# The scan's two pairs of head tiles run half a slot apart in eight steps, with the next slot's products beside the levels and fewer throwaway matmuls

### What is the reference?

```python
def rwkv_scan(S0, r, decay, kk, a, k, v, reverse, emit):
    """S_t = S_{t-1} diag(w_t) - (S_{t-1} kk_t)(kk_t*a_t)^T + v_t k_t^T ;  y_t = S_t r_t."""
    ...
    def step(S, inp):
        r_t, w_t, kk_t, b_t, k_t, v_t = inp
        sa = jnp.einsum('bhij,bhj->bhi', S, kk_t)
        S = S * w_t[:, :, None, :] - sa[..., None] * b_t[:, :, None, :] + v_t[..., None] * k_t[:, :, None, :]
        if emit:
            return S, jnp.einsum('bhij,bhj->bhi', S, r_t)
        return S, None
...
s_cf, s_cb, y_c = rwkv_bidir(feats_c, s0, s0, not is_last)
_, _, y_x = rwkv_bidir(feats_x, s_cf, s_cb, True)
```

### What was edited?

The two pairs are now APART = 4 steps apart, in slots of eight steps instead of nine. The step of its own for a slot's products is gone: the products of the next slot are made in step 4 of the present one, masked in steps 4 and 5, and the transposes stand in step 6. `a_t` and `guess` get two buffers; the PSUM banks are dealt anew, with one pair of banks (C) shared by both pairs for products and transposes. VectorE's masks are cut into `ab_mask` and `kr_mask`. Two throwaway matmuls stand where four stood, and none after the last level. The loop has 112 steps instead of 118. Lines that only rename banks or buffers are left out.

```diff
-    P_BANK, S_BANK = HP, HP + HP // 2
+
+    A_BANK, B_BANK, C_BANK, S_BANK = 0, 2, 4, 6
     LAST = SLOTS - 1
-
-    PRODUCTS, LEVEL0, NEWTON = 0, 1, LEVELS + 1
+    LAST_LEVEL = LEVELS - 1
+
+    NEWTON = LEVELS
     STEPS = NEWTON + 1
-    LAG = 1
-
-    U_LEVEL, S_LEVEL, AFTER_LEVEL = 1, 3, 4
+    APART = STEPS // 2
+
+    U_STEP, STATE_STEP, AFTER_STEP, PRODUCTS_STEP, KR_STEP, TURN_STEP = 1, 2, 3, 4, 5, 6
...
-        atr = ph.sb("a_t", [P, HP, 2, CH], F16)
-
-        guess = ph.sb("guess", [P, 2, HP, 2, CH], F16)
+        atr = ph.sb("a_t", [P, 2, HP, 2, CH], F16)
+        guess = ph.sb("guess", [P, 2, 2, HP, 2, CH], F16)
...
         def steps():
 
-            for n in range(SLOTS * STEPS + LAG * PAIRS[-1]):
-                yield [(p, *divmod(n - LAG * p, STEPS)) for p in PAIRS if 0 <= n - LAG * p < SLOTS * STEPS]
+            for n in range(SLOTS * STEPS + STEPS - PRODUCTS_STEP + APART):
+                at = [(p, *divmod(n - APART * p + PRODUCTS_STEP - STEPS, STEPS)) for p in PAIRS]
+                yield [(p, i, s) for p, i, s in at if n >= APART * p and i < SLOTS]
...
@@ -1622,9 +1617,9 @@
 
             for i in range(SLOTS):
                 one_less(0, i)
+                if 1 <= i < S_OF:
+                    to_end(pool, i)
                 one_less(1, i)
-                if i + 1 < S_OF:
...
+            def turned(p, i):
+                act.wait_ge(tr_ready[p], i + 1)
+                if i >= 2:
+                    act.wait_ge(st_ready[p], i - 1)
+                act.copy(bket[:, i % 2, pair(p)], four(C_BANK)).then_inc(tr_copied[p], 1)
+
+            def level(p, i, l):
+                act.wait_ge(t_ready[p], LEVELS * i + l + 1)
+                if l == 0:
+                    act.copy(guess[:, i % 2, 0, pair(p)], four(A_BANK + p)).then_inc(t_copied[p], 1)
+                elif l < LAST_LEVEL:
+                    act.copy(changed(p, i, l),
+                             ps[:, A_BANK + p].rearrange("p (k q b s) -> p k q b s", k=2, q=4, s=1 << l)).then_inc(t_copied[p], 1)
+                else:
+                    act.copy(inv[:, pair(p)], four(A_BANK + p)).then_inc(t_copied[p], 1)
+                    act.copy(inv_t[:, pair(p), 0::2], four(B_BANK + p)).then_inc(t_copied[p], 1)
+
             for now in steps():
                 for p, i, s in now:
-                    l = s - LEVEL0
-                    if s == PRODUCTS and i < S_OF:
-                        act.wait_ge(tr_ready[p], i + 1)
-                        if i >= 2:
-                            act.wait_ge(st_ready[p], i - 1)
-                        act.copy(bket[:, i % 2, pair(p)], joins(p)).then_inc(tr_copied[p], 1)
-                    if i and s == PRODUCTS:
-                        w_copy(p, i - 1)
-                    if i and l == U_LEVEL:
+                    if s == U_STEP + 1 and i >= 1:
                         u_copy(p, i - 1)
+                    if s == PRODUCTS_STEP + 1 and i >= 0:
+                        w_copy(p, i)
+                    if s == TURN_STEP + 1 and 0 <= i < S_OF:
+                        turned(p, i)
                 for p, i, s in now:
-                    l = s - LEVEL0
-                    if l == 0:
-                        act.wait_ge(t_ready[p], TURNS * i + 1)
...
-                    elif 0 < l < LAST_LEVEL:
-                        act.wait_ge(t_ready[p], TURNS * i + l + 1)
-                        act.copy(changed(p, l),
...
-                        for j, u in enumerate(units(p)):
-                            act.wait_ge(t_ready[p], TURNS * i + l + 2 * j + 1)
-                            act.copy(inv[:, u], half(u, T_HALF).rearrange("p (h t) -> p h t", t=CH)).then_inc(t_copied[p], 1)
-                            act.copy(inv_t[:, u, 0::2], half(u, TT_HALF).rearrange("p (h t) -> p h t", t=CH)).then_inc(
-                                t_copied[p], 1)
-            for p in PAIRS:
-                w_copy(p, LAST)
+                    if s < LEVELS and i >= 0:
+                        level(p, i, s)
...
-            def masks(p, i):
+            def ab_mask(p, i):
 
                 dve.wait_ge(m_ready[p], 2 * (i + 1))
-                dve.copy_predicated(ab[:, pair(p)], keep(0), products_of(p, T_HALF)).then_inc(ab_ready[p], 1)
+                if i:
+                    dve.wait_ge(system_ready[p], i)
+                dve.copy_predicated(ab[:, pair(p)], keep(0), products_of(C_BANK, 0)).then_inc(ab_ready[p], 1)
                 dve.wait_ge(ab_ready[p], i + 1)
-                dve.tensor_tensor(atr[:, pair(p)], ab[:, pair(p)], for_pair(k.ident[:]), ALU.add).then_inc(at_ready[p], 1)
+                dve.tensor_tensor(atr[:, i % 2, pair(p)], ab[:, pair(p)], for_pair(k.ident[:]), ALU.add).then_inc(at_ready[p], 1)
+
+            def kr_mask(p, i):
                 if i:
                     dve.wait_ge(w_ready[p], i)
-                dve.copy_predicated(kr[:, pair(p)], keep(0), products_of(p, TT_HALF)).then_inc(kr_ready[p], 1)
+                dve.copy_predicated(kr[:, pair(p)], keep(0), products_of(C_BANK, 1)).then_inc(kr_ready[p], 1)
+                dve.wait_ge(at_ready[p], i + 1)
+                dve.tensor_tensor(guess[:, i % 2, 1, pair(p)], atr[:, i % 2, pair(p)], for_pair(k.level[:, 0]),
+                                  ALU.mult).then_inc(g0_ready[p], 1)
...
+            def residual(p, i):
+                dve.wait_ge(g_ready[p], i + 1)
+                dve.tensor_tensor(er[:, pair(p)], for_pair(k.ident[:]), four(A_BANK + p), ALU.subtract).then_inc(er_ready[p], 1)
+
+            def newton(p, i):
+                dve.wait_ge(n_ready[p], i + 1)
+                if i:
+                    dve.wait_ge(u_ready[p], i)
+                dve.tensor_tensor(ttf[:, pair(p)], four(B_BANK + p), inv_t[:, pair(p), 0::2].bitcast(F32), ALU.add).then_inc(
+                    ttf_ready[p], 1)
...
@@ -1761,31 +1766,27 @@
                 enter(p, 0, state)
             for now in steps():
                 for p, i, s in now:
-                    if s == PRODUCTS:
-                        masks(p, i)
-                    elif s == NEWTON:
-                        dve.wait_ge(g_ready[p], i + 1)
-                        dve.tensor_tensor(er[:, pair(p)], for_pair(k.ident[:]), joins(p), ALU.subtract).then_inc(er_ready[p], 1)
-                    else:
-                        level(p, i, s - LEVEL0)
+                    if s == NEWTON and i >= 0:
+                        residual(p, i)
+                    elif s and i >= 0:
+                        level(p, i, s)
                 for p, i, s in now:
-                    if s - LEVEL0 == AFTER_LEVEL and 1 <= i <= S_OF:
+                    if s == AFTER_STEP and 1 <= i <= S_OF:
                         after(p, i - 1)
-                    if s == NEWTON:
-                        dve.wait_ge(n_ready[p], i + 1)
-                        if i:
-                            dve.wait_ge(u_ready[p], i)
-                        dve.tensor_tensor(ttf[:, pair(p)], heads(p, TT_HALF),
-                                          inv_t[:, pair(p), 0::2].bitcast(F32), ALU.add).then_inc(ttf_ready[p], 1)
-
+                    if s == PRODUCTS_STEP and i + 1 < SLOTS:
+                        ab_mask(p, i + 1)
+                    if s == KR_STEP and i + 1 < SLOTS:
+                        kr_mask(p, i + 1)
+                    if s == NEWTON and i >= 0:
+                        newton(p, i)
...
             def products(p, i):
-                if i:
-                    pe.wait_ge(ttf_ready[p], i)
+
+                done = i if p == 0 else i + 1
+                if done:
+                    pe.wait_ge(kr_ready[1 - p], done)
+                turned = min(done - 1, S_OF)
+                if turned > 0:
+                    pe.wait_ge(tr_copied[1 - p], turned)
                 for q, src in enumerate((k.beta, k.kappa)):
                     for u in units(p):
                         for h in range(2):
-                            mm = pe.matmul(product(p, q, u, h), src[rows_of(h), u, cols(i)], k.alpha[rows_of(h), u, cols(i)],
+                            mm = pe.matmul(product(C_BANK, q, u, h), src[rows_of(h), u, cols(i)], k.alpha[rows_of(h), u, cols(i)],
                                            start=True, stop=True)
                             if u == 2 * p + 1 and q == 1:
                                 mm.then_inc(m_ready[p], 1)
-                if i < S_OF:
-                    pe.wait_ge(staged_b, 2 * (i + 1))
-                    for j, u in enumerate(units(p)):
-                        for q in range(2):
-                            mm = pe.transpose(joins(p)[:, j, q], bke[:, u, q], k.ident[:])
-                    mm.then_inc(tr_ready[p], 1)
+
+            def turns(p, i):
+                pe.wait_ge(staged_b, 2 * (i + 1))
+                if i + 1 < SLOTS:
+                    pe.wait_ge(kr_ready[p], i + 2)
+                for j, u in enumerate(units(p)):
+                    for q in range(2):
```

(143 more changed lines are left out.)

19 lines of the change are left out of this document (removed).

### What did one profiled run look like?

How to read it: one execution, slowest core, us unless ns; L and a number is a source line. 1 busy time by engine, 2 the same in 40 slices (tenths; PEclk the granted TensorE clock), 3 DMA queues, 4 the chain that set the end, 5 groups by cost and what they waited for, 6 DMA issues and landing times. The chain is left out here.

```text
span 2268.8 us, 30139 instructions; the slowest of 8 cores (2256.0 to 2268.8 us)
## 1 busy us (share of the span) xinstructions
PE 1918.9 (85%) x12763; PEld 1590.8 (70%) x12763; DVE 1108.9 (49%) x1849; ACT 630.9 (28%) x976; POOL 168.3 (7%) x140
## 2 busy tenths in 40 slices
PE   5999999999999999983988699863388888856687
PEld 2688888888888888861866588751288777744565
DVE  5653443444444344447011256448755555544665
ACT  2611112112112111115122321253333333324554
POOL 0000000000000000005300000004322221101000
PEclk8999999999999999995999799876699999987799
DMA  8322112123113113110111311200000000019692
GB/s 282 123 91 84 65 65 92 62 70 101 66 56 112 56 56 112 47 37 29 47 38 56 102 66 49 100 9 0 1 2 2 2 2 7 2 52 328 233 301 105
DMA packets 43269, 176.58 MB, mean 78 GB/s; under 512 B 6112, under 2 KB 9984, under 8 KB 35712
## 3 DMA queue, kind: packets, MB, share of 16 engines
q1 hardware_dynamic: 43136, 174.66, 22.9%
HBM read 169.10 MB, written 5.54 MB: 77 GB/s over the span
## 5 line engine op out<-in xcount | busy, mean ns | idle before, releaser
L166 PE MATMUL ffn_ps<-h_lo,ffn_w_hi 128*128 128x512 f32 (+1 forms) x1056 | 375.0, 355 | 3.1 <-DVE ffn_w_lo L691 3.1
L167 PE MATMUL ffn_ps<-h_hi,ffn_w_lo 128*128 128x512 f32 (+1 forms) x1056 | 374.7, 355 | 0.0
L168 PE MATMUL ffn_ps<-h_hi,ffn_w_hi 128*128 128x512 f32 (+1 forms) x1056 | 374.4, 355 | 0.0
L166 PEld LDWEIGHTS ffn_ps<-h_lo,ffn_w_hi 128*128 128x128 f32 x1056 | 200.4, 190 | 31.3 <-DVE ffn_w_lo L691 3.4
L167 PEld LDWEIGHTS ffn_ps<-h_hi,ffn_w_lo 128*128 128x128 f32 x1056 | 200.4, 190 | 27.8
L168 PEld LDWEIGHTS ffn_ps<-h_hi,ffn_w_hi 128*128 128x128 f32 x1056 | 200.2, 190 | 27.8
L753 DVE SCALAR_TENSOR_TENSOR first<-ffn_ps,gate,first 128x512 f32<-128x512 f32 (+1 forms) x264 | 170.5, 661 | 92.6 <-PE ffn_ps L168 92.6
L740 DVE TENSOR_TENSOR ffn_a_whole<-ffn_a_whole,ffn_ps 128x512 f32<-128x512 f32 (+1 forms) x66 | 39.5, 599 | 356.6 <-PE ffn_ps L168 355.4
L166 PE MATMUL ffn_ps<-ffn_a_lo,ffn_w_hi 128*128 128x512 f32 (+1 forms) x528 | 188.0, 356 | 5.8 <-DVE first L753 5.8
L167 PE MATMUL ffn_ps<-ffn_a_hi,ffn_w_lo 128*128 128x512 f32 (+1 forms) x528 | 187.1, 354 | 0.0
L168 PE MATMUL ffn_ps<-ffn_a_hi,ffn_w_hi 128*128 128x512 f32 (+1 forms) x528 | 186.8, 354 | 0.0
(11 more groups left out here) (400 smaller groups left out, 3663.0 us busy)
## 6 DMA issues: line engine op xcount, KB each, us to landing
ffn_raw<-in_w_ffn_dram SPq DMA_DIRECT2D x66, 512.0 KB, 4.4
first<-in_w_gu_dram SPq DMA_DIRECT2D x17, 1024.0 KB, 6.5
ffn_ada_w<-in_w_ada_late_dram SPq DMA_DIRECT2D x32, 512.0 KB, 3.5
row<-in_w_ada_late_dram SPq DMA_DIRECT2D x32, 512.0 KB, 3.6
ada_ada_w<-in_w_ada_dram SPq DMA_DIRECT2D x6, 2048.0 KB, 18.3
projection_raw<-in_w_rw_dram SPq DMA_DIRECT2D x15, 512.0 KB, 5.0
first<-in_w_gate_dram SPq DMA_DIRECT2D x6, 1024.0 KB, 18.8
first<-in_w_down_dram SPq DMA_DIRECT2D x6, 1024.0 KB, 6.0
```

The costliest lines, as they stand in the source:

```text
L166: pe.matmul(out, whi, alo, start=start, stop=False)
L167: pe.matmul(out, wlo, ahi, start=False, stop=False)
L168: return pe.matmul(out, whi, ahi, start=False, stop=stop)
```

### How fast was the old version?

| | |
|---|---|
| time, median of 3 runs | 2274.22 us (2270.72 to 2409.74) |
| the profiled execution's own time | 2270.58 us |
| its span, slowest core (core 6) | 2268.8 us |
| spans of the eight cores | 2256.0 to 2268.8 us |
| mean granted TensorE clock of core 6, share of full speed | 0.925 |
| TensorE matmul (PE) busy | 1918.9 us, 85% |
| VectorE (DVE) busy | 1108.9 us, 49% |
| ScalarE (ACT) busy | 630.9 us, 28% |
| throwaway matmuls (L1923), first and last start | 1632.8 and 1996.3 us |
| first and last matmul of level 0 (L1853) | 1632.6 and 1980.0 us |

### What was predicted before the run?

In the scan it took TensorE as nearly full in program order, with VectorE's queue setting one step per half. 13 slots times 3.9 us, 51, less about 7 for stagger: 2274 becomes 2230 us, range 2198 to 2264 eight times in ten.

### Faster or slower?

The edit saved 1.5% of the run time.

The changed kernel took 2235.12 and 2241.59 us, the kernel before 2270.72, 2274.22 and 2271.30 us: a ratio of 0.9852, 95% interval [0.9813, 0.989], 34 us of 2272.

A forecast was written before the change was run, and what follows sets the result against it.

The forecast's parts named there:

- nearly even chances: Whole kernel: faster by over 2% at 0.46, within 2% at 0.48, slower by over 2% at 0.06.
- The slot after: Scan loop: a slot becomes two halves of four steps, 12.3 us each, 24.6 us in all.
- The loop's saving: Scan: 13 slots times 3.9 us is 51 us saved, less about 7 us at the end, leaving 44.
- the slot before: Scan loop before the change: 28.5 us a slot, from level 0 at 1632.6 and 1980.0 us, 12 slots, about 5 us lag.
- Throwaways priced at 0.08 us of busy time each: TensorE in the scan: 60 of 104 throwaways a slot dropped, 4.9 us; some stood in waits and cost nothing.
- three of 2.6 us: Scan, each half slot: three steps at a level step's 2.6 us, with the moved products and masks beside them.
- The long step: Scan, each half's fourth step: VectorE's mask 0.42, residual 0.69, state update 1.9, Newton addition 0.69, waits about 0.8: 4.5 us.
- The stagger's cost at the ends: End of the scan: the pairs' stagger gives back three more steps, about 7 us.
- The way to slower: Scan: fewer throwaways may drop the clock to 1.2 GHz; in half of it, about 2330 us; slower by over 2%: 0.06.

### Why was the prediction right, and where it was off?

The forecast was 2230 us, 44 below a time before of 2274, with nearly even chances for faster by over 2% and for within 2%; measured were 2235 and 2242 us, a ratio of 0.9852 [0.9813, 0.989], inside the range of 2198 to 2264. The slot after was forecast well, and by the mechanism that the runs show. The loop's saving, forecast at 44 us and measured at 41.8, came out close partly by luck: the slot before was taken too short and the slots counted too many, and the two errors partly cancel.

**The main cause of the gain is the new order of the scan's steps.** A slot is the work on one chunk of 128 tokens; there are 13 in the scan's loop. With the new order and throwaways put back to 88 of 104 a slot, the slot fell from 29.0 to 26.0 us and the kernel to 0.9892 [0.9844, 0.994] of its time before; the kernel before with its throwaways halved and the old order kept stayed at 28.1 to 28.8 us and its time within noise (ratio 0.9981 [0.9937, 1.0025]). The other 1.4 us of the 4.3 come from the throwaways that were dropped in the new order. Over the loop that is 374.6 to 332.8 us on core 6. The new order is several things at once: the pairs four steps apart, no step of its own for the products, more buffers. Which of them gives how much was not separated; with the pairs five steps apart and all else as changed, the slot was 25.9 us instead of 24.7.

**Throwaways priced at 0.08 us of busy time each.** The forecast counted 4.9 us of TensorE's work a slot as dropped and said that some of it cost nothing. In the new order, dropping 44 shortened the slot by 1.4 us and the last 44 by another 1.2: 0.03 us each.

**Half a slot is four steps, forecast as three of 2.6 us and one of 4.5.** Measured: 2.86, 2.49, 2.46 and 4.34 us, 12.15 against 12.3, in one half. The other half took 12.7 us and is cut differently: 4.34, 3.41, 2.49 and 2.46, with VectorE waiting 2.81 us for TensorE before the residual, which the forecast of two equal halves did not have. The slot was 24.7 against 24.6. The long step is VectorE's queue, as forecast: a level mask, a residual, the state update and the Newton addition ahead of the next level's mask. Doing the Newton addition (0.69 us) twice lengthened the step of each half that ends behind it by 0.73 us and no other, 1.4 to 1.5 us a slot; doing an addition of the same length twice in the next step lengthened the slot by nothing (24.68 against 24.66 us), as VectorE had 0.7 us to spare there. With 88, 44 and no throwaways the long step took 4.34, 4.34 and 4.42 us, while the other three together took 8.5, 7.8 and 7.2: those are TensorE's.

**The slot before was undersized.** I took 28.5 us from the first and last level 0, less 5 us of lag between the pairs; the traces have 29.0 on core 6 and 28.7 on the two cores whose clock did not fall. The saving per slot was 4.3 us (4.1 on those two) and not 3.9, but it was multiplied by all 13 slots, where only 11 lie between the stretched start and end.

**The stagger's cost at the ends.** Taken at 7 us for three more steps; measured as what is missing from eleven slots' 47.1 us to the loop's 41.8, it was 5.3 us. It is not the steps alone: the clock was at its lower level in 15 of the loop's first 19 us on core 6, before in 5, and no run separates the two. The loop's saving was forecast at 44 and measured at 41.8 us on core 6.

**From the loop to the kernel.** One step went unsaid and did not hold: that what the loop saves comes off the slowest core in full. On six cores the profiled span fell by 38 to 46 us, but on cores 4 and 5 by 27 and 22. On core 4 the granted clock was 0.81 between 90 and 240 us, in code that the change doesn't touch, and its loop started 16 us late. The metric takes the slowest of eight cores, so the kernel gained 34 us instead of 42. Other profiled executions, one of them of the kernel before with fewer throwaways, show such a stretch as well, each on two cores; the one of the kernel before shows none. Nothing measured ties such a stretch to the change.

**The way to slower, a clock that falls without the throwaways,** didn't come in the loop's middle. The granted clock there was 1.00 with 44 throwaways a slot and also with none, where the slot was 23.5 us. At the ends it did fall: in the first 15 to 19 us on seven cores, with 44 or 88 throwaways alike, and without any also in the last 14 us. In the old order it fell in the middle too: to 0.97 on core 6 between 1700 and 1800 us with all 104, to 0.93 on core 5 with 48. The Trainium skill, "TensorE: Matmul & The Clock Gate", Part 1, lets the clock follow how busy TensorE has lately been. Summed over 100 us that does not sort these traces: the clock fell at 89 and at 83 of 100 us busy in the old order and kept 1.00 at 80 to 82 in the new one. How the waits are spread was not isolated.

### What carries over to other kernels?

Two chains that each wait at the same kind of step may be worth shifting against each other, so that one's waits are filled by the other's work (here the shift was tried together with other moves, and one step more of it cost 1.2 us a slot); but lay out each in-order engine's queue step by step first, since the longest queue of a step sets it, here VectorE's in one step and TensorE's in the others, and work on another engine is free up to that step's slack. Price matmuls that only keep the clock up again after each change that makes the engine denser: dropping one saved 0.01 to 0.02 us in the loose order, where the clock then fell more often, and 0.03 us in the tight one, where in the loop's middle it did not. And a gain in one stage of an eight-core kernel reaches the metric only as far as the slowest core is slow for the same reason.

### What did the runs show of the hardware?

- A GpSimd operation holds up VectorE operations with two operands in SBUF. With the pairs five steps apart, 0.3 us operations of VectorE on 128x128 operands took 0.93 to 1.32 us while a GpSimd operation of 1.05 to 1.27 us ran, and ended 0.15 to 0.17 us after it. In the changed kernel one of them shows it too (0.63 us at 1786.14 instead of 0.30), beside this operation on core 6:

```profile
1785.33 1.28 POOL L1615 TENSOR_TENSOR sc_one_less_alpha_beta<-ident,sc_alpha_beta 128x512 f32<-128x512 f32 x1 [0.82 <-PE sc_ps L1882]
```

  The operation before it, which reads one operand from PSUM, took its usual 0.28 us beside the same GpSimd operation (1785.82). The Trainium skill, "SBUF — State Buffer", section "SBUF: two separate sides", says that VectorE operations with two SBUF inputs and GpSimd take turns at a shared pair of ports for whole instructions; these rows agree.
- Beside 0.5 and 1.0 the granted clock has a third value here, 0.81: for 158 us on core 4 and 159 us on core 5 of the changed kernel, and in three of the other seven profiled executions for 108 to 161 us, on cores 0 and 1 twice and on cores 2 and 3 once. The other two cores of the same die showed no 0.81 in these executions.
- At the start of the loop the granted clock was at 0.5 for 15 to 25 us in the new order and for 5 to 9 us in the old one, and then rose to 1.0.
